# Thirteen of 32 input tiles transposed by a DMA from SBUF to SBUF instead of on TensorE

**Trace summary.** How to read it: one execution, slowest core, us unless ns; L and a number is a source line. 1 busy time by engine, 2 the same in 40 slices (tenths; PEclk the granted TensorE clock), 3 DMA queues, 4 the chain that set the end, 5 groups by cost and what they waited for, 6 DMA issues and landing times.

```text
span 1544.6 us, 31653 instructions; the slowest of 8 cores (1540.5 to 1544.6 us)
## 1 busy us (share of the span) xinstructions
PE 1486.0 (96%) x11830; PEld 887.1 (57%) x12048; DVE 573.7 (37%) x1153; ACT 807.7 (52%) x1154; POOL 114.8 (7%) x172
## 2 busy tenths in 40 slices
PE   3899999899999999999999999999999999999997
PEld 2455555566666666666666666666666665444443
DVE  3677658412421243222421243213421232333333
ACT  3545344265666666666666566665666567111111
POOL 1211111100000000000000000000000011000000
PEclk9999999999999999999999999999999999999999
DMA  9864765301411412402321531131221158444342
GB/s 238 193 181 127 164 161 130 59 15 29 65 29 29 60 25 42 56 15 32 48 46 29 87 56 39 29 56 18 40 54 29 28 80 148 143 163 164 137 163 109
DMA packets 71544, 128.09 MB, mean 83 GB/s; under 512 B 47458, under 2 KB 49762, under 8 KB 63074
## 3 DMA queue, kind: packets, MB, share of 16 engines
q1 hardware_dynamic: 61460, 90.36, 21.8%
q0 software_dynamic: 9936, 35.69, 14.7%
HBM read 134.45 MB, written 16.78 MB: 98 GB/s over the span
## 4 chain that ended last, share of the span: by engine, by line
PE 93%; DMA 3%; issue 1%; DVE 1%; ACT 0%; POOL 0%; DVEq 0%; SPq 0%; POOLq 0%; ACTq 0%
PE PS L489 28%; PE PS L522 15%; PE PS L624 14%; PE PS L509 14%; PE PS L462 7%; PE PS L478 7%; PE PS L455 6%; PE PS L435 2%; DMA QT<-QB 1%; DMA MIX<-x_own 1%; DMA MIX<-gin 1%; DVE MIX L793 1%; PE PS L496 0%; DVE WR L1035 0%; DVE QN L813 0%
## 5 line engine op out<-in xcount | busy, mean ns | idle before, releaser
L737 ACT ACTIVATE PG<-PS,SMALL 128x1024 bf16<-128x1024 f32 x512 | 570.5, 1115 | 367.2 <-PE PS L509 364.0
L489 PE MATMUL PS<-HN,WR 128*128 128x512 bf16 x1753 | 441.0, 379 | 2.1
L522 PEld LDWEIGHTS PS<-V,PG 128*128 128x128 bf16 x4096 | 270.9, 98 | 100.9 <-issue 2.8
L522 PE MATMUL PS<-V,PG 128*128 128x129 bf16 x4096 | 316.7, 220 | 0.4
L489 PEld LDWEIGHTS PS<-HN,WR 128*128 128x128 bf16 x1792 | 174.2, 98 | 207.7
L624 PE MATMUL PS<-HN,MIX 128*128 128x512 bf16 x753 | 174.9, 379 | 0.8
L509 PE MATMUL PS<-QT,KT 128*128 128x512 bf16 x463 | 142.4, 381 | 7.7 <-DMA QT<-QB 5.0
L509 PE MATMUL PS<-OGQ,KT 128*128 128x512 bf16 x458 | 140.7, 379 | 2.8
L462 PEld LDWEIGHTS PS<-WQA,HN 128*128 128x128 bf16 x2048 | 122.9, 98 | 22.7 <-issue 0.5
L478 PE MATMUL PS<-HN,WQA 128*128 128x512 bf16 x483 | 129.1, 379 | 1.5
L462 PE MATMUL PS<-WQA,HN 128*128 128x128 bf16 x2048 | 130.4, 220 | 0.0
(11 more groups left out here) (105 smaller groups left out, 1188.4 us busy)
## 6 DMA issues: line engine op xcount, KB each, us to landing
WR<-wcv POOLq DMA_DIRECT2D x28, 512.0 KB, 7.0
MIX<-x_own SPq DMA_DIRECT2D x11, 1024.0 KB, 9.4
MIX<-x_oth SPq DMA_DIRECT2D x11, 1024.0 KB, 7.9
WQA<-x_own SPq DMA_DIRECT2D x10, 1024.0 KB, 6.7
TAB<-tabq SPq DMA_DIRECT2D x32, 256.0 KB, 3.7
HN<-wout POOLq DMA_DIRECT2D x12, 512.0 KB, 14.4
WR<-x_own SPq DMA_DIRECT2D x6, 1024.0 KB, 5.8
WQA<-x_oth SPq DMA_DIRECT2D x5, 1024.0 KB, 8.0
```

The costliest lines, as they stand in the source:

```text
L489: ins = pe.matmul(out=PS[:, conv_bank(n), :], lhsT=WC[w_home(wi)][:, kc, :], rhs=HN[:, b, kc, :], start=(kc == 0), stop=(kc == KC - 1))
L522: ins = pe.matmul(out=PS[:, 4 + qt // 2, (qt % 2) * 256:(qt % 2) * 256 + 129], lhsT=PT[e % 3][:, i, qt * 128:(qt + 1) * 128], rhs=V1[:, h ...
L737: act.activation(out=PT[e % 3], in_=PS[:, 2 * (e % 2):2 * (e % 2) + 2, :], func=AF.Exp, bias=NEGB, scale=1.0).then_inc(a_ex, 1)
```

**Timings so far.**

| | before |
|---|---|
| median of 3 runs (range) | 1547.2 us (1545.49 to 1547.61) |
| profiled execution, its own time | 1546.13 us |
| its span, slowest core | 1544.6 us |
| TensorE matmul busy | 1486.0 us (96%) |
| VectorE busy | 573.7 us (37%) |
| ScalarE busy | 807.7 us (52%) |
| share of the chain of waits on TensorE | 93% |
| share of that chain on the transposes of the fronts (L435) | 2% |

**Reference program.**

```python
hn = rmsnorm(h, norm_in[layer])                            # h: (4, 4096, 2048)
proj = jnp.einsum('bsd,de->bse', hn, w_in[layer])          # (B,S,6656)
q, k, v, g_attn, cb, cc, cx, g_conv = jnp.split(proj, split_idx, axis=-1)
attn = gqa_attention(q, k, v, q_norm[layer], k_norm[layer], tables) * jax.nn.silu(g_attn)
conv = short_conv(cb, cc, cx, conv_w[layer], conv_b[layer]) * jax.nn.silu(g_conv)
mixed = jnp.concatenate([attn, conv], axis=-1)             # (B,S,2048)
h = h + jnp.einsum('bse,ed->bsd', mixed, w_out[layer])
return rmsnorm(h, norm_final)
```

**Modification.** Fronts 6, 8, ..., 30 are no longer transposed by TensorE nor copied out of PSUM by ScalarE and VectorE. SyncE's queue issues one DMA transpose for each, from HNB[0] straight into HN or HNO. The key/value projection of such a front waits on that DMA, and so does VectorE before it writes HNB[0] again. The other fronts go as before, with the semaphore counts adapted.

```diff
+def by_dma(f):
+    return 6 <= f <= 30 and f % 2 == 0
+
+
+def pe_fronts(f):
+    return len([1 for i in range(f) if not by_dma(i)])
+
+
+def dma_fronts(f):
+    return len([1 for i in range(f + 1) if by_dma(i) and i % 2 == f % 2])
...
+            def front_transpose(f):
+                sp.wait_ge(v_hn, f + 1)
+                if f > NOT:
+                    sp.wait_ge(s_kv, f - 2)
+                    dst = HNO[f % 2]
+                else:
+                    o = f - 1
+                    dst = HN[:, o // 4, :, (o % 4) * 128:(o % 4 + 1) * 128]
+                sp.dma_start_transpose(out=dst, in_=HNB[f % 2]).then_inc(d_ft[f % 2], 16)
...
             for f in range(4, NFR):
+                if by_dma(f - 3):
+                    front_transpose(f - 3)
                 load_x(f)
...
+            for f in range(NFR - 3, NFR):
+                if by_dma(f):
+                    front_transpose(f)
             for p in range(NPAIR - 3, NPAIR):
                 k_transpose(p)
...
                 if f > 0:
-                    pe.wait_ge(a_ht, f)
-                    pe.wait_ge(v_ht, f)
+                    pe.wait_ge(a_ht, pe_fronts(f))
+                    pe.wait_ge(v_ht, pe_fronts(f))
...
-                pe.wait_ge(a_ht, f + 1)
-                pe.wait_ge(v_ht, f + 1)
+                if by_dma(f):
+                    pe.wait_ge(d_ft[f % 2], 16 * dma_fronts(f))
+                else:
+                    pe.wait_ge(a_ht, pe_fronts(f + 1))
+                    pe.wait_ge(v_ht, pe_fronts(f + 1))
...
             for f in range(NFR):
-                if f + 1 < NFR:
+                if f + 1 < NFR and not by_dma(f + 1):
...
-                if f >= 2:
-                    dve.wait_ge(s_tr, f - 1)
+                if f >= 2 and by_dma(f - 2):
+                    dve.wait_ge(d_ft[f % 2], 16 * dma_fronts(f - 2))
+                elif f >= 2:
+                    dve.wait_ge(s_tr, pe_fronts(f - 1))
```

More of the change, by code:

```diff
@@ L32 @@
 CC, CX, CB, GC = 0, 1, 2, 3
-def last_front(p):
-    return 2 * p + 2
+def by_dma(f):
[4 more added lines that the diff above has]
+    return len([1 for i in range(f + 1) if by_dma(i) and i % 2 == f % 2])
 N1 = 32
@@ L253, in build_program @@
         d_y = [sem("d_y%d" % i) for i in range(3)]
+        d_ft = [sem("d_front_tr0"), sem("d_front_tr1")]
         d_kt = sem("d_k_tr")
@@ L581, in _ @@
                 if f in S1_HALO:
-                    pe.wait_ge(a_ht, f + 2)
+                    pe.wait_ge(a_ht, pe_fronts(f + 2))
                     conv_halo(4 * S1_HALO[f] + CC, 4, 0)
@@ L645, in front_copy @@
                 n = rows(f)
-                act.wait_ge(s_tr, f + 1)
+                act.wait_ge(s_tr, pe_fronts(f + 1))
                 src = PS[:, 4, :].bitcast(BF16).rearrange("p (a b) -> p a b", a=8)[:, :, 0:n]
@@ L798, in front_copy @@
                 n = rows(f)
-                dve.wait_ge(s_tr, f + 1)
+                dve.wait_ge(s_tr, pe_fronts(f + 1))
                 src = PS[:, 5, :].bitcast(BF16).rearrange("p (a b) -> p a b", a=8)[:, :, 0:n]
```

**Estimate beforehand.** The prediction took TensorE to set the pace where the change acts. It summed 8 us gained in the steady part, less 4 for front 8 and 1 for early input loads, to 3 us gained: 1544 us, range 1535 to 1570 us.

**Effect.** New time over old: 1.0118, so slower.

The kernel became slower: 1566.28 us median of four runs (1556.57 to 1571.92) against 1547.4 us, a ratio of 1.0118 with a 95% interval of 1.0074 to 1.0163. The profiled execution was the fastest of the four (1556.57 us, span 1555.0 us), so its trace shows the smaller part of the loss. On both chips used here some executions, of the kernel before too, ran with the cores of a die at a lower clock (1594 to 1831 us); the comparisons leave them out.

A forecast was written before the change was run, and what follows sets the result against it.

The forecast's parts named there:

- TensorE's saving: First stage: each of thirteen fronts moved to DMA saves TensorE 1.1 us, 13 to 14 us at most, all on the path.
- The room: Between VectorE's finished tile and TensorE's projection 11 us seem free; SyncE's in-order queue, with key transposes first, leaves about 5.
- In the steady part the DMA then just arrives, or costs up to 1 us: Steady fronts: a landing of 4 to 6 us about fits the room, so 11 fronts x 0.7 us = 8 us gained.
- Front 8: No conv projections to hide behind at this front: some 7 us less room, so a wait of about 4 us.
- The early input loads: Early input loads, now behind the DMA transposes on the queue, may cost another 1 us.
- The way to the other side: DMA time proportional to size, or shared engines and landing after some 8 us: 25 us more, 1572 us; slower given 0.40.
- The size: Time of one 512 KB DMA transpose: estimated 4 to 6 us, since 64 KB and 128 KB both land in 2.4 us.

**Why the prediction was wrong.**

- **The main cause.** Some of the DMA transposes land after TensorE is due for them. They stand on SyncE's in-order queue behind the transposes of the rotated keys, so they go out 6.4 to 8.1 us after their tile is ready, and there they also meet GpSimd's loads of conv weights. With the same 13 fronts and only the place on the queue changed, they went out 0.1 to 0.5 us after the tile, TensorE waited at most 0.4 us for one, and the kernel took 1537.9 and 1539.8 us, where the change as it stands took 1566.28 and the kernel before 1547.4. That reordering mends both parts at once, and no run prices them apart. With the weight loads held back until the transpose had landed, but in the old order, the slowest landing fell from 17.1 to 7.8 us and the profiled execution took 1549.95 us (in its other three runs two neighbouring cores at a granted clock of 0.974 made 1569 to 1572 us, which decides nothing), yet the stretch from front 7 to 11 still took 33.6 us against 26.6 before. So the meeting makes the longest waits, and the lost room is enough by itself to keep the early fronts at a loss.
- **TensorE's saving** was put at 1.1 us a front, 13 to 14 us at most, and used at 0.7 us for 11 fronts, with small waits taken off. Right in kind, 1.1 a little high in size: where nothing waited for a DMA, ten fronts gave 8.9 us, 0.89 each.
- **The room.** That the key transposes hold the DMA transpose back and leave about 5 us of 11 was right. What was wrong was to take a typical landing time of 4 to 6 us against a room of 5 us and book a gain of 8 us. The step that failed is "In the steady part the DMA then just arrives, or costs up to 1 us". Transposes with no weight load near did land after a median of 4.6 us, as estimated. But those issued within 0.9 us of a weight load took 7.5 to 17.5 us, and the ten later fronts (from front 11 to 32) gave 0.8 us on the median core instead of the 7 that 0.7 us each would make.
- **Front 6** was not in the sum at all: 11 steady fronts and front 8 make 12 of the 13. It meets two weight loads at 61 us. With these held back it landed after 4.4 to 4.8 us and not after 7.4 to 17.1. From front 7 to 9 the median core lost 5.5 us, the slowest 10.5: 17.1 us to landing, an 11.6 us wait, then two projections that began at half clock and took 8.5 us instead of 6.9.
- **The clock** was in no term. From front 7 to 11 TensorE's granted clock was 0.5 for 7 to 17 us on each core, where in the kernel before seven cores of eight kept 1.00. Half of the time in which it worked at that clock, my estimate of the cost, is 2.1 to 5.7 us a core, median 3.4, against a median of 4.4 us of waits for the DMA in the same stretch.
- **Front 8** was put at a wait of about 4 us. With front 6 mended but the old order kept, TensorE waited 3.3 to 6.4 us for it (median about 5); where front 6 was late, TensorE had already stood still and front 8 cost less (3.1 us on the slowest core).
- **The early input loads** behind the transposes were put at another 1 us. The wait for the tile of front 9, which can hang on such a load, was 2.0 us on every core before and 0.4 to 4.0 us after (median 2.2), so this term was small, at most 2 us on a core.
- **The way to the other side** named the right event, engines shared so that the DMA lands after some 8 us, and its end of 1572 us was near the slowest run. That nearness is in part luck, for it was wrong in reach: it charged all 13 fronts with 3 us, while on the slowest core of the trace front 6 cost 11.6 us, front 8 3.1 us and the others 0 to 1.8. Being slower was given 0.40, and the forecast of 1544 us stood on the typical landing.
- **The size** from the Trainium skill: its page "DMA: Bandwidth & Descriptors" (Latency and other measured facts) gives DMA transposes an effective 261 GB/s where a middle dimension is not contiguous, and a DMA about 2 us of fixed cost. From these my estimate is 2.0 + 2 = 4 us for 512 KB; the quickest here landed after 4.3 us, which agrees. The same page of the Trainium skill (Rules for kernel authors) says that DMAs of different issuing engines run on the same 16 engines and interleave. The trace agrees, in a harsher form: 8 us at a DMA share of 1.23 and 99 GB/s with a transpose, two weight loads and input loads in flight.
- **Left open.** Three of the four timed runs of the change were slower (1564 to 1572 us) than the profiled one, and their slowest cores have no trace. That transposes landed later in them is likely, since the offset between the two queues differs from core to core (0.1 to 1.3 us at front 6), but it was not shown. Nor was it told apart whether the transpose is slowed by the weight load's traffic or by its kind, f32 turned into bf16 on GpSimd's queue; loads of another kind were not put beside it.

**What to carry to other kernels.**

Before work moves from an engine to a DMA, look at what stands ahead of that DMA on its in-order queue, and issue it at the moment its input is ready. Here that one place was worth some 27 us, over three times what the change could gain. Give a DMA that TensorE waits for room for its slowest landing, not for its median: one late landing costs the wait and then the clock (here 11.6 us, then 1.6 us more). And look at what other queues issue in the same microsecond; the mean DMA share (0.6 in the steady part of the kernel before) doesn't show it.

**What the runs showed of the hardware.**

- A 512 KB transpose from SBUF to SBUF landed after 4.3 us at best and 4.6 us at the median with no weight load near. Issued from 0.1 us after to 0.9 us before a 512 KB weight load on GpSimd's queue, it landed after 7.5 to 17.5 us, in the two slow cases looked at closely with the DMA engines shown busy at 75 to 99 GB/s, and a burst of 372 to 424 GB/s after it.
- Its issue occupied SyncE's queue for 1.5 to 3.5 us in the changed kernel's trace, and for 6.94 us at front 6 of the slowest core; the key transposes of 64 KB took 1.2 us each in the steady part (2.46 us for two). The loads behind it on the queue went out only when its issue was over.
- TensorE's granted clock was 0.50, 1.2 GHz, while it stood idle for front 6 (70 to 78 us) and for the first eight matmuls after that; from 82 to 88 us it was at 1.00 again.
